# A 31-tap depthwise convolution on TensorE: 256-column matmuls split into 64-column ones, in a decoder trunk on eight cores

**Profiler page.** One profiled execution on the slowest core, in us unless ns is written; L12 is line 12 of the kernel. 1 busy time (PEld: TensorE's weight loads), 2 busy tenths in 40 slices (PEclk: granted clock), 3 DMA queues, 4 the chain that ended last, 5 costly groups with the idle time before them and its releaser, 6 DMA issues.

```text
span 3422.1 us, 50688 instructions; the slowest of 8 cores (3400.2 to 3422.1 us)
## 1 busy us (share of the span) xinstructions
PE 3234.2 (95%) x15790; PEld 1552.1 (45%) x16080; DVE 1738.3 (51%) x3008; ACT 1437.1 (42%) x2741; POOL 662.2 (19%) x996
## 2 busy tenths in 40 slices
PE   6789999799999999999999999999999999999997
PEld 2545444344444444544444444454444544454443
DVE  5565325653367533674346732476336653267433
ACT  3454313653327522474324732266332753147421
POOL 3321004220032100430014200232003210033000
PEclk9999999899999999999999999999999999999999
DMA  7969645544564444444537344354456444444441
GB/s 155 213 140 172 105 81 102 149 83 74 111 189 110 78 75 83 122 88 84 111 91 211 75 74 74 86 131 86 75 111 180 111 81 81 75 105 99 78 78 54
DMA packets 136327, 366.36 MB, mean 107 GB/s; under 512 B 32384, under 2 KB 41856, under 8 KB 136064
## 3 DMA queue, kind: packets, MB, share of 16 engines
q0 software_dynamic: 66048, 227.58, 38.7%
q1 hardware_dynamic: 69472, 134.47, 12.2%
q10 hardware_dynamic: 544, 1.05, 0.1%
HBM read 530.81 MB, written 34.60 MB: 165 GB/s over the span
## 4 chain that ended last, share of the span: by engine, by line
PE 83%; DMA 6%; ACT 4%; DVE 3%; issue 3%; POOL 0%; SPq 0%; DVEq 0%; ACTq 0%; another core or an unknown queue 0%; POOLq 0%
PE ps L453 83%; ACT arena L464 4%; DMA arena<-wts 2%; DVE arena L468 2%; DMA wbf<-arena 1%; DMA arena<-arena 1%; DVE arena L478 1%; DMA arena<-xT 1%; DVE arena L943 0%; DMA outT<-arena 0%; POOL arena L832 0%; SPq L781 0%; DVE arena L474 0%; POOL arena L468 0%; ACT L492 0%
## 5 line engine op out<-in xcount | busy, mean ns | idle before, releaser
L453 PE MATMUL ps<-arena 128*128 128x512 bf16 (+2 forms) x15782 | 3232.7, 365 | 177.2 <-DMA arena<-arena 38.1
L453 PEld LDWEIGHTS ps<-arena 128*128 128x128 bf16 x16072 | 1551.4, 98 | 1857.7 <-issue 213.6
L464 ACT ACTIVATE arena<-arena 128x512 bf16<-128x512 f32 (+4 forms) x1361 | 769.4, 617 | 1166.8 <-DVE arena L468 1095.3
L468 DVE TENSOR_TENSOR arena<-arena 128x512 f32<-128x512 f32 (+1 forms) x1280 | 867.0, 688 | 689.9 <-ACT arena L464 672.6
L468 DVE TENSOR_TENSOR arena<-ps,arena 128x512 f32<-128x512 f32 (+1 forms) x448 | 303.9, 687 | 680.1 <-PE ps L453 576.1
L464 ACT ACTIVATE arena<-ps 128x512 f32<-128x512 f32 (+1 forms) x608 | 361.0, 595 | 620.2 <-PE ps L453 600.2
L419 POOL DMA_DIRECT2D arena<-wts x400 | 215.0, 539 | 1790.4 <-PE ps L453 1698.5
L464 ACT ACTIVATE arena<-ps,arena 128x256 f32<-128x256 f32 (+2 forms) x441 | 229.6, 535 | 156.6 <-DVE arena L474 71.0
L468 DVE TENSOR_TENSOR arena<-arena,ps 128x512 f32<-128x512 f32 x256 | 175.6, 686 | 127.3 <-PE ps L453 117.5
L468 POOL TENSOR_TENSOR arena<-arena 128x512 f32<-128x512 f32 x128 | 169.7, 1332 | 276.6 <-ACT arena L464 185.3
L473 POOL TENSOR_SCALAR arena<-arena 128x256 bf16<-128x256 f32 x128 | 135.8, 1061 | 379.2 <-DVE arena L956 276.5
(11 more groups left out here) (14 smaller groups left out, 47.9 us busy)
## 6 DMA issues: line engine op xcount, KB each, us to landing
arena<-wts POOLq DMA_DIRECT2D x400, 512.0 KB, 5.7
arena<-wbf SPq DMA_DIRECT2D x64, 512.0 KB, 6.8
arena<-wbf SPq DMA_DIRECT2D x48, 576.0 KB, 3.8
arena<-xT SPq DMA_DIRECT2D x30, 512.0 KB, 6.1
outT<-arena SPq DMA_DIRECT2D x6, 2048.0 KB, 10.0
arena<-xT SPq DMA_DIRECT2D x6, 2048.0 KB, 12.8
arena<-bands POOLq DMA_DIRECT2D x16, 576.0 KB, 8.5
wbf<-arena SPq DMA_DIRECT2D x16, 576.0 KB, 10.4
```

Of the source, the lines that this page charges most:

```text
L453: ins = e.matmul(ps.ap, lhsT=l_, rhs=r_, start=(first and i == 0), stop=(last and i == n - 1))
L464: return e.activation(**kw)
L468: S.op(eng, lambda e: e.tensor_tensor(out=out.ap, in0=a.ap, in1=b.ap, op=op), reads=[a, b], writes=[out])
```

**Old kernel.**

| | us |
|---|---|
| median of 3 runs (lowest to highest) | 3424.64 (3413.47 to 3507.78) |
| the profiled execution | 3423.67 |
| its span, slowest core (all cores 3400.2 to 3422.1) | 3422.1 |
| TensorE matmul busy | 3234.2 (95%) |
| VectorE busy | 1738.3 (51%) |
| ScalarE busy | 1437.1 (42%) |
| GpSimd busy | 662.2 (19%) |
| share of TensorE in the chain that ended last | 83% |

**Reference program.**

```python
D_MODEL = 1024; BATCH = 8; SEQ = 4096; DEPTH = 2; K_B = 31; D_B = 512; D_FF = 4096

# mixer B: Conformer conv module (GLU -> dwconv31 -> channel norm -> swish)
glu = v_b * jax.nn.sigmoid(g_b)
cb = causal_dwconv(glu, conv_b_w) + conv_b_bias      # out[t] = sum_k w[k] * x[t-30+k], per channel
y_b = jax.nn.silu(layer_norm(cb, ln_b_g, ln_b_b))    # (B, S, 512)

for l in range(DEPTH):
    h = h + mixer_block(rms_norm(h), ...)            # W_in, y_a, y_b, W_out
    h = h + memory_cross_attention(rms_norm(h), rms_norm(mem), ...)
    h = h + sqrelu_mlp(rms_norm(h), w_up, w_down)
out = rms_norm(h)
```

**Patch.** Each 256-column matmul chain of the convolution becomes four chains of 64 columns. Every chain goes through the same nine matrices in turn, so each matrix is loaded four times per group. The columns computed, the PSUM region written and the order of the nine taps are the same; 144 load and matmul pairs in each convolution become 576.

```diff
                 for gg in range(2):
                     g = 2 * cc + gg
                     g0 = g * glc.stride
-                    mm(sub(ps, gg * CW, (gg + 1) * CW),
-                       [(slot.full[:, (gg * NM + m) * 128:(gg * NM + m + 1) * 128], glc.full[:, g0 + HM - m:g0 + HM - m + CW]) for m in range(NM)],
-                       [slot.r(), glc.c(g)])
+                    for z in range(CW // 64):
+                        o = g0 + HM + z * 64
+                        mm(sub(ps, gg * CW + z * 64, gg * CW + (z + 1) * 64),
+                           [(slot.full[:, (gg * NM + m) * 128:(gg * NM + m + 1) * 128], glc.full[:, o - m:o - m + 64]) for m in range(NM)],
+                           [slot.r(), glc.c(g)])
                 ring_free(1)
                 spawn(conv_evac(cc, ps))
```

**Effect.** The edit cost 2.0% of the run time.

| | before | after |
|---|---|---|
| median of 10 runs, us | 3423.81 | 3490.39 |
| the profiled execution, us | 3423.67 | 3490.13 |
| its span, slowest core, us | 3422.1 | 3488.6 |
| TensorE matmul busy, us | 3234.2 | 3287.6 |
| packets of the instruction queue q8 | 135 | 162 |

The ratio is 1.0203, 95% interval 1.019 to 1.0216: 67 us slower, clear of noise; whether by over 2% the interval leaves open. The forecast was 3580 us, 3545 to 3640. The medians are over all runs, some of which met the chip in a slower state, and the ratio compares the others alone.

What follows compares the result with a forecast made beforehand. The prediction took TensorE to bound the kernel in the convolutions, by the load and issue of each short pair. It summed 3424.6 + 172 - 16 to about 3580 us, 8 times in 10 between 3545 and 3640.

Steps and rivals of the forecast that it cites:

- 68 ns for a load and 64-column matmul pair: In the convolution on TensorE: estimated cost of each of 576 pairs, nearer the lower bound, making one convolution 39.2 us.
- 172 us more in eight convolutions: In the eight convolutions: each takes 39.2 us in place of 17.69, 21.5 more, adding 172 us in all.
- 16 us given back elsewhere: Behind a first-tile convolution: TensorE's 19.5 us DMA wait shrinks because it comes 20 us later and stores have drained; 16 us.
- the lower bound of 63 ns: Pair cost in the convolution: 64 one-column matmuls took 4.0 us, 63 ns each; at that pace 149 us are added.
- the 84 ns of the 128-column group: Pair cost in the convolution, upper bound: 512 matmuls of 128 columns took 42.9 us; at that pace 246 us are added.
- The rival that the prediction named: In the convolution: loads overlap fully, a pair costs 31 ns, convolution stays 17.7 us, total about 3420 us; within 2%, chance 0.04.
- ScalarE and VectorE fall behind in nothing: In the convolution both only follow TensorE; evacuations and sums get more time per slot, so no cost was added for them.

**Why the prediction was wrong.**

**The kernel lost its time in the convolutions, as forecast, but not by the price of a pair.** The forecast was 3580 us, from 68 ns for a load and 64-column matmul pair: 172 us more in eight convolutions, 16 us given back elsewhere. Measured were 3490.39 us, 67 us slower, ratio 1.0203 (1.019 to 1.0216). A pair takes 29 ns from start to start (median of the trace), 31 ns averaged over 125 of them, and 144 pairs with 256 columns took 110 ns each at the full clock. Without breaks and at the full clock 576 short pairs take 17.07 us and 144 long ones 15.77, so the pairs themselves add 1.3 us to a convolution, 10 us in all, not 172. An own load for each 64 columns is almost entirely hidden.

**The step that failed is the lower bound of 63 ns, read from the group of one-column matmuls.** The forecast put a 64-column pair at 68 ns, just above what the kernel's one-column matmuls, each with its own load, seemed to take. They were busy for 4.0 us in 64 matmuls, and I took the quotient for a pace. But they come in groups of four, and busy time runs on to the modelled end of the last. One of them has a mean of 166 ns, while their starts lie 25 to 29 ns apart in the trace (but for two at 70 and 72): three steps of 26 ns and one end of 166 are 244 ns, 61 for each of four. The same holds for the 84 ns of the 128-column group, in runs of 4 to 16, whose true step is 55 to 56 ns. A quotient of busy time is a pace only in a long unbroken run. The rival that the prediction named, 31 ns for a pair and a time of about 3420 us, had the pair right and missed the time for the next reason. That the kernel came out slower at all, as forecast, is luck: with the right price for a pair the forecast's own sum gives about 3419 us.

**The main cause of the 67 us is instruction supply, which no term of the forecast held.** TensorE stood still 48.4 us in 22 breaks on the slowest core, ended by nothing but "issue". Every break of over 0.6 us falls after instruction 187 or 188 of a block of 256, on all six cores with a complete trace, and the queue that brings instructions moves blocks of 16 KB. Short pairs use up a block in 4 us; with the weight loads running, blocks came 5.2 to 8.6 us apart. When the weight loads around the convolution were cut to a thirty-second in the last three tiles, with the convolution unchanged, blocks came 3.7 to 4.2 us apart, and the breaks in those six convolutions fell from 35.7 to 0.7 us on the mean of the cores. What the change adds to the six fell from 53 to 9 us, and what it costs the kernel from 66.6 to 17.5 us. With 128-column matmuls, whose block lasts about 7 us, 1152 more pairs cost nothing clear of noise (ratio 0.9995, 0.9972 to 1.0018), where a fixed cost for each pair would have given 1.0065. The place of the breaks is what ties the loss to the blocks. How the loads hold a block up isn't shown: cutting them relieves memory and DMA engines together.

The Trainium skill, "Runtime: NRT & Kernel Launch", section "Instruction fetch mechanics", says that an engine's instructions stream in 16 KiB blocks of 256 and that crossing a boundary is mostly hidden. The traces agree on the block, and on the hiding for matmuls of 128 columns and more; at 64 columns beside full DMA engines it isn't hidden, about 3 breaks for each convolution, the longest 5.6 us.

**The sum, over the mean of eight cores.** The eight convolutions took 132.1 us before and 206.1 after, 74 more. Of that 49.9 us are breaks (starts over 0.4 us apart), about 10 the pairs themselves, and the remaining 14 go with the lower clock: stretches at 1.2 GHz inside the convolutions grew from 11.4 to 46.0 us, breaks included, and behind a break a stretch of 3.4 us held 66 pairs where 3.9 us at 2.4 GHz held 127. The 14 us are what is left over, not measured apart.

**The part given back was right in kind and too large in amount.** Behind the convolution of the first tile's second layer TensorE had waited for a DMA that stood behind stores, and the forecast gave 16 us back because TensorE would come there some 20 us later. On the slowest cores the wait went from 19.51 to 3.47 us, just that. But TensorE was late there mostly by the breaks, not by the price of the pairs, and the wait ended 6 us later too (at 653.07 us against 646.63); on the mean of the eight cores the wait went from 18.1 to 8.1 us, 10 us less. The sum closes so: 74 us more in the convolutions, 7 less between the first and the second, 11 less between the second and the third, where this wait lies, and 7 more in the rest, which are not traced to a place. That is 63 us, the growth of the mean span of the cores (3410.4 to 3473.4); the median of the runs grew by 67.

**ScalarE and VectorE fall behind in nothing**, as expected: no break inside a convolution waits for either.

**What to carry to other kernels.**

Before cutting matmuls short, compare the time of 128 load and matmul pairs with the time in which a block of instructions arrives under that stretch's own DMA traffic: here a block of 256 instructions that lasted 7 us cost nothing clear of noise, and one that lasted 4 us stopped TensorE beside full DMA engines and almost never beside quiet ones. Look for "issue" idle time that comes at a fixed number of instructions; it calls for fewer instructions or for quieter DMA there, and no semaphore will show it. Read the pace of short instructions from their starts, never from busy time over count in short groups.

**What the runs showed of the hardware.**

- A 128x128 load with a 64-column matmul repeats every 29 ns at the full clock, with one column every 25 to 29, with 128 columns every 55 to 56, with 256 every 109. The Trainium skill, "TensorE: Matmul & The Clock Gate", section "Wait — 56ns, not 53.3ns?", gives columns over 2.4 GHz plus about 2.5 ns for matmuls back to back, and never below about 25 ns; the trace agrees, 29 ns for 64 columns, here with a load before each.
- Weight loads that the kernel before doesn't feel (ratio 1.0014 with those around the later convolutions cut) go with instruction blocks so late that TensorE stops for up to 5.6 us at a time; with them cut the stops in those convolutions were gone but for 0.7 us.
- A stop of 2.4 us was followed by 3.4 us at 1.2 GHz, so that break cost more than its length. Of 183 breaks 72 had such a stretch behind them.
